# Whole-tile turns in the chunked recurrence, and an earlier product of key scores and values

### What does this kernel compute?

```python
def rwkv7_recurrence(r, decay, k, v, a, b):
    """S_t = S_{t-1} diag(decay_t) + (S_{t-1} a_t) b_t^T + v_t k_t^T ;  y_t = S_t r_t."""
    def step(s, inp):
        r_t, w_t, k_t, v_t, a_t, b_t = inp
        sa = jnp.einsum("bhvk,bhk->bhv", s, a_t)
        s = s * w_t[:, :, None, :] + sa[..., None] * b_t[:, :, None, :] + v_t[..., None] * k_t[:, :, None, :]
        y = jnp.einsum("bhvk,bhk->bhv", s, r_t)
        return s, y
    ...
```

### What was edited?

The turns are no longer made head by head. For each of four pairs of tiles one transpose of a whole tile (128 channels by 64 positions) goes to partitions 0 to 63 of one PSUM bank, and one matmul of the other tile with the identity goes to partitions 64 to 127. The values and the keys go to bank 4, b to bank 5. The copies out of PSUM read one bank. In the turned tiles, and with them in the scores, the heads of the second four tiles stand in another order (`natural`), and the products that read them index accordingly. `turn_v` and `turn_k` wait for less, `scores_k` for one more mask, and `rows_from_values` is issued ahead of the fifth join instead of behind it.

```diff
@@ -2548,6 +2548,7 @@
     QH, QW = KT // 2, KT // 2 * CH
     own = lambda i, p0: p0
     other = lambda i, p0: p0 if i < QH else HD - p0
+    natural = lambda i, p0: i if p0 == 0 else (i + QH) % KT
     quads = [(i, p0) for g in range(QH) for i in (g, QH + g) for p0 in (0, HD)]
     in_two = lambda off: sb(off, NH).rearrange("p (b t) -> p b t", b=2)
     two_by_head = lambda off: sb(off, NH).rearrange("p (b i t) -> p b i t", b=2, t=CH)
@@ -2569,6 +2570,10 @@
     def chunk_at(off, c, i, p0):
         t = off + i * TP + c * CH
         return A[p0:p0 + HD, t:t + CH]
+
+    def turned_at(off, i, p0):
+        q, c = other(i, p0), off + i % QH * P + p0
+        return A[q:q + HD, c:c + CH]
 
     UB, UW, FC, F_ = R_, T1 + FFN_K - 1, B_, K_
     HALF = FT // 2
@@ -2916,13 +2921,13 @@
         pe.wait_ge(S("prep_done"), KT)
         pe.wait_ge(S("wk_g"), 1)
 
-        def per_head(bank, part, out, *terms):
+        def per_head(bank, part, out, *terms, tile=lambda i, p0: i):
             for g in range(QH):
                 for j, (lhs, rhs) in enumerate(terms):
                     for i in (g, QH + g):
                         for p0 in (0, HD):
                             q, c = out(i, p0), part * QW + g * CH
-                            mm = pe.matmul(PS[q:q + HD, bank + i // QH, c:c + CH], lhs(i, p0), rhs(i, p0),
+                            mm = pe.matmul(PS[q:q + HD, bank + tile(i, p0) // QH, c:c + CH], lhs(i, p0), rhs(i, p0),
                                            start=(j == 0), stop=(j == len(terms) - 1))
             return mm
 
@@ -2931,15 +2936,15 @@
                 for j, (lhs, rhs) in enumerate(terms):
                     for i in (g, QH + g):
                         for p0 in (0, HD):
-                            mm = pe.matmul(PS[p0:p0 + HD, 6 + i // QH, g * CH:g * CH + CH], lhs(i, p0), rhs(i, p0),
+                            mm = pe.matmul(PS[p0:p0 + HD, 6 + natural(i, p0) // QH, g * CH:g * CH + CH], lhs(i, p0), rhs(i, p0),
                                            start=(first and g == 0 and j == 0), stop=not first, skip_group_check=True)
             return mm
 
         def scores(n, off, done):
             for i, p0 in quads:
-                c, t, q = i % QH * 2 * CH, i * TP + n * CH, other(i, p0)
+                c, t, q = i % QH * 2 * CH, natural(i, p0) * TP + n * CH, other(i, p0)
                 rows_and_keys = A[p0:p0 + HD, R_:R_ + 2 * (A_ - R_)].rearrange("p (g t) -> p g t", g=2)[:, :, t:t + CH]
-                mm = pe.matmul(PS[q:q + HD, 4 + i // QH, c:c + 2 * CH], chunk_at(off, n, i, p0), rows_and_keys,
+                mm = pe.matmul(PS[q:q + HD, 4 + i // QH, c:c + 2 * CH], chunk_at(off, n, natural(i, p0), p0), rows_and_keys,
                                start=True, stop=True)
             mm.then_inc(S(done), 1)
 
@@ -2950,26 +2955,29 @@
             scores(n, B_, "wk_sb")
 
         def scores_k(n):
+            pe.wait_ge(S("wk_mb"), 2 * n + 2)
             pe.wait_ge(S("wk_ve"), n + 1)
             scores(n, K_, "wk_sk")
 
-        def turn(n, off, part, done):
-            per_head(4, part, other, (lambda i, p0: chunk_at(off, n, i, p0), lambda i, p0: ident[p0:p0 + HD, p0:p0 + HD]))\
-                .then_inc(S(done), 1)
+        def turn(n, off, bank, done):
+            for g in range(QH):
+                pe.transpose(PS[0:HD, bank, g * P:g * P + P], at(off + g * TP + n * CH, CH), ident)
+                mm = pe.matmul(PS[HD:P, bank, g * P:g * P + P], at(off + (QH + g) * TP + n * CH, CH), ident,
+                               start=True, stop=True)
+            mm.then_inc(S(done), 1)
 
         def turn_v(n):
             pe.wait_ge(S("wk_x0"), n + 1)
             pe.wait_ge(S("wk_al1"), n + 1)
-            pe.wait_ge(S("wk_mb"), 2 * n + 2)
-            turn(n, V_, 0, "wk_tv")
+            pe.wait_ge(S("wk_mb"), 2 * n + 1)
+            turn(n, V_, 4, "wk_tv")
 
         def turn_b(n):
             pe.wait_ge(S("wk_mk"), 2 * n + 2)
-            turn(n, B_, 1, "wk_tb")
+            turn(n, B_, 5, "wk_tb")
 
         def turn_k(n):
-            pe.wait_ge(S("wk_be"), n + 1)
-            turn(n, K_, 0, "wk_tk")
+            turn(n, K_, 4, "wk_tk")
 
         def join(n, level):
             if level == 1:
@@ -3000,28 +3008,29 @@
                 pe.wait_ge(S("wk_oe"), c)
                 pe.wait_ge(S("wk_ga"), c)
             add_per_head(True, (lambda i, p0: score_at(W_MK[z], i, other(i, p0), 1),
-                                lambda i, p0: head_at(W_VT[z], i, other(i, p0)))).then_inc(S("wk_wv"), 1)
+                                lambda i, p0: turned_at(W_VT[z], i, p0))).then_inc(S("wk_wv"), 1)
 
         def rows_from_state(c):
             pe.wait_ge(S("wk_g"), c + 1)
             pe.wait_ge(S("wk_wv"), c + 1)
-            add_per_head(False, (lambda i, p0: chunk_at(A_, c, i, p0), lambda i, p0: head_at(W_G, i, p0)))\
+            add_per_head(False, (lambda i, p0: chunk_at(A_, c, natural(i, p0), p0), lambda i, p0: head_at(W_G, natural(i, p0), p0)))\
                 .then_inc(S("wk_w"), 1)
 
         def solved(c):
             pe.wait_ge(S("wk_we"), c + 1)
             pe.wait_ge(S("wk_xte"), JOINS * (c + 1))
-            per_head(6, 1, other, (lambda i, p0: head_at(W_XT[c % 2], i, p0), lambda i, p0: head_at(W_W, i, p0)))\
+            per_head(6, 1, other, (lambda i, p0: head_at(W_XT[c % 2], i, p0), lambda i, p0: head_at(W_W, natural(i, p0), p0)))\
                 .then_inc(S("wk_u"), 1)
 
         def outputs_from_state(c):
             pe.wait_ge(S("wk_ue"), c + 1)
-            add_per_head(True, (lambda i, p0: head_at(W_G, i, p0), lambda i, p0: chunk_at(R_, c, i, p0))).then_inc(S("wk_os"), 1)
+            add_per_head(True, (lambda i, p0: head_at(W_G, natural(i, p0), p0),
+                                lambda i, p0: chunk_at(R_, c, natural(i, p0), p0))).then_inc(S("wk_os"), 1)
 
         def outputs(c):
             z = c % 2
             pe.wait_ge(S("wk_os"), c + 1)
-            add_per_head(False, (lambda i, p0: head_at(W_VT[z], i, other(i, p0)), lambda i, p0: score_at(W_MK[z], i, other(i, p0), 0)),
+            add_per_head(False, (lambda i, p0: turned_at(W_VT[z], i, p0), lambda i, p0: score_at(W_MK[z], i, other(i, p0), 0)),
                          (lambda i, p0: head_at(W_U, i, other(i, p0)), lambda i, p0: score_at(W_MB[z], i, other(i, p0), 0)))\
                 .then_inc(S("wk_o"), 1)
 
@@ -3029,8 +3038,8 @@
             z = c % 2
             pe.wait_ge(S("wk_ke"), c + 1)
             pe.wait_ge(S("wk_be"), c + 1)
-            per_head(6, 1, own, (lambda i, p0: head_at(W_KT[z], i, other(i, p0)), lambda i, p0: head_at(W_VT[z], i, other(i, p0))),
-                     (lambda i, p0: head_at(W_BT[z], i, other(i, p0)), lambda i, p0: head_at(W_U, i, other(i, p0))))\
+            per_head(6, 1, own, (lambda i, p0: turned_at(W_KT[z], i, p0), lambda i, p0: turned_at(W_VT[z], i, p0)),
+                     (lambda i, p0: turned_at(W_BT[z], i, p0), lambda i, p0: head_at(W_U, i, other(i, p0))), tile=natural)\
                 .then_inc(S("wk_gp"), 1)
 
         g_rhs = lambda k, c0, cn: at(LO + (k + 1) * LW + 1 + c0, cn, 0, (P, 32)[k])
@@ -3073,11 +3082,11 @@
             turn_b(n)
             joined(n, 4)
             turn_k(n)
+            rows_from_values(n)
             join(n, 5)
             if n + 1 < NCH:
                 scores_b(n + 1)
             joined(n, 5)
-            rows_from_values(n)
             rows_from_state(n)
         g_up_tile(0)
         g_up_tile(1)
@@ -3271,6 +3280,10 @@
             act.wait_ge(S(ready), n + 1)
             nc.scalar.activation(in_two(dst), made_at(bank, part), ACT.Copy).then_inc(S(done), 1)
 
+        def turn_take(dst, bank, ready, n, done):
+            act.wait_ge(S(ready), n + 1)
+            nc.scalar.activation(sb(dst, NH), PS[:, bank, :], ACT.Copy).then_inc(S(done), 1)
+
         def turned_over(n, src, done):
             for p0 in (0, HD):
                 q = HD - p0
@@ -3306,13 +3319,13 @@
             if now:
                 chunk_take(W_U, 6, 1, "wk_u", c, "wk_ue")
             join_take(n, 1)
-            chunk_take(W_VT[n % 2], 4, 0, "wk_tv", n, "wk_ve")
+            turn_take(W_VT[n % 2], 4, "wk_tv", n, "wk_ve")
             join_take(n, 2)
             join_take(n, 3)
-            chunk_take(W_BT[n % 2], 4, 1, "wk_tb", n, "wk_be")
+            turn_take(W_BT[n % 2], 5, "wk_tb", n, "wk_be")
             if now:
                 outputs_take(c, "wk_ga")
-            chunk_take(W_KT[n % 2], 4, 0, "wk_tk", n, "wk_ke")
+            turn_take(W_KT[n % 2], 4, "wk_tk", n, "wk_ke")
             join_take(n, 4)
             join_take(n, 5)
             chunk_take(W_W, 6, 0, "wk_w", n, "wk_we")
```

### What does the profiler show before the change?

The page is one execution under the profiler, slowest core; times in us unless marked ns, Lnnn a source line. Parts: engine busy times, 40 slices in busy tenths (PEclk is TensorE's granted clock), DMA queues, the critical chain, the costliest instruction groups (busy, mean ns, idle before and its releaser), DMA issues. The chain is left out here.

```text
span 4097.9 us, 64251 instructions
## 1 busy us (share of the span) xinstructions
PE 3820.2 (93%) x27686; PEld 2540.4 (62%) x27686; DVE 1645.2 (40%) x2714; ACT 1053.5 (26%) x2220; POOL 807.7 (20%) x657
## 2 busy tenths in 40 slices
PE   8999977899999899989999799999989999979888
PEld 6777766687888666655555444444766688723322
DVE  2585765455444434446334300000535554411112
ACT  2112544312111223334211321121314341211111
POOL 2100012033550121212233101100322144300000
PEclk9999999999999899999999899999999999989999
DMA  3584300232233122010112499998220112399997
GB/s 116 180 304 165 87 26 4 90 121 96 84 90 85 54 72 70 27 42 21 53 51 103 177 399 410 410 412 354 81 90 27 42 49 105 121 376 426 427 427 306
DMA packets 196790, 673.79 MB, mean 164 GB/s; under 512 B 12174, under 2 KB 78414, under 8 KB 171678
## 3 DMA queue, kind: packets, MB, share of 16 engines
q1 hardware_dynamic: 190782, 649.76, 41.5%
q0 software_dynamic: 5728, 19.93, 1.6%
HBM read 647.50 MB, written 25.98 MB: 164 GB/s over the span
## 5 line engine op out<-in xcount | busy, mean ns | idle before, releaser
L559 PE MATMUL psum<-arena 128*128 128x264 f32 (+2 forms) x7120 | 1784.6, 413 | 14.2 <-DVE arena L627 6.5
L559 PEld LDWEIGHTS psum<-arena 128*128 128x128 f32 x7120 | 1350.0, 190 | 442.5 <-issue 11.3
L594 ACT ACTIVATE arena<-psum 128x256 f32<-128x256 f32 (+2 forms) x405 | 169.8, 419 | 930.4 <-PE psum L559 875.0
L1484 PE MATMUL psum<-arena 128*64 128x512 f32 x1536 | 345.3, 601 | 42.1 <-DMA arena<-in_w_e 39.1
L458 POOL TENSOR_TENSOR arena<-arena 128x512 f32<-128x512 f32 (+1 forms) x114 | 164.8, 1446 | 1016.2 <-PE psum L559 965.6
L1489 PE MATMUL psum<-arena 128*32 128x512 f32 x3072 | 347.6, 593 | 0.9 <-ACT arena L1851 0.7
L2439 DVE TENSOR_TENSOR arena<-arena,psum 128x512 f32<-128x512 f32 x32 | 22.0, 688 | 739.2 <-PE psum L1499 484.6
L1484 PEld LDWEIGHTS psum<-arena 128*64 128x64 f32 x1536 | 109.5, 138 | 264.5 <-issue 226.2
L386 PE MATMUL psum<-arena 128*128 128x265 f32 (+2 forms) x1120 | 256.9, 389 | 3.3 <-ACT arena L3187 3.3
L386 PEld LDWEIGHTS psum<-arena 128*128 128x128 f32 (+1 forms) x1120 | 210.2, 189 | 44.9 <-ACT arena L3187 3.7
L1489 PEld LDWEIGHTS psum<-arena 128*32 128x32 f32 x3072 | 98.5, 110 | 188.5 <-issue 172.0
(11 more groups left out here) (420 smaller groups left out, 4088.9 us busy)
## 6 DMA issues: line engine op xcount, KB each, us to landing
arena<-in_w_e SPq DMA_DIRECT2D x192, 2048.0 KB, 15.2
arena<-in_w_in SPq DMA_DIRECT2D x38, 2048.0 KB, 8.1
arena<-in_w_ada SPq DMA_DIRECT2D x24, 2048.0 KB, 11.7
arena<-in_ffn_up SPq DMA_DIRECT2D x22, 1024.0 KB, 7.6
arena<-in_w_branch SPq DMA_DIRECT2D x6, 2048.0 KB, 7.7
arena<-in_ffn_down SPq DMA_DIRECT2D x8, 1408.0 KB, 8.2
arena<-in_w_in SPq DMA_DIRECT2D x16, 512.0 KB, 4.4
arena<-in_w_out SPq DMA_DIRECT2D x4, 2048.0 KB, 7.8
```

The source lines that it names most:

```text
L559: mm = pe.matmul(PS[:, bank, 0:cn], loaded, moved, start=fresh and k == 0, stop=k == h - 1, skip_group_check=not fresh)
L594: nc.scalar.activation(dst, PS[:, c if made == M5 else a, 0:cn], ACT.Copy, scale=scale).then_inc(S("sv_cp"), 1)
L1484: mm = pe.matmul(PS[c * HD:c * HD + HD, b + (m > 0), :], x(kk), w[:, k, c * BW:c * BW + BW], start=(kk == 0), stop=(kk == KT - 1))
```

### What were the times without the change?

| what | before |
| --- | --- |
| time, median of 3 runs | 4096.24 us (4095.45 to 4096.84) |
| span of the profiled execution | 4097.9 us |
| TensorE matmul busy (PE) | 3820.2 us, 93%, x27686 |
| TensorE weight load busy (PEld) | 2540.4 us, 62% |
| VectorE busy (DVE) | 1645.2 us, 40% |
| ScalarE busy (ACT) | 1053.5 us, 26% |
| GpSimd busy (POOL) | 807.7 us, 20% |
| small 64x64 matmuls of the recurrence at L2925 | x4544, from 554.0 to 758.0 us |
| PE busy from 575 to 729 us | 109.7 us of 154.0, granted clock 1.00 |

### Did it help?

About level: a run takes 0.27% more time than it did.

| | before | changed |
| --- | --- | --- |
| time, median of 16 runs each | 4096.92 us (4090.53 to 4106.85) | 4110.57 us (4101.56 to 4120.11) |
| ratio to before, 95% interval | | 1.0027 (1.0017 to 1.0038) |
| span of the profiled execution | 4097.9 us | 4111.9 us |
| small matmuls of the recurrence, first to last start | 554.0 to 758.0 us | 553.5 to 773.7 us |
| records of TensorE matmuls | 27686 | 27146 |

The kernel became slower by 0.27%, 11 us by the ratio and 14 us by the medians. In the profiles the stage that was changed holds all of it and a little more: 220.2 us from the first to the last small matmul, against 204.0.

A forecast was written before the change was run, and what follows sets the result against it. The prediction took TensorE's instruction supply to bound the recurrence: 15.8 us saved by fewer records, less 3 us for the chain through VectorE and ScalarE, gave -13 us and 4083 us, between 4076 and 4091 us.

The forecast's parts named there:

- What bounds the stage: Recurrence, about 204 us: TensorE waits for instructions, one packet per 127 or so matmuls and weight loads, about every 3.7 us.
- What the removed records are worth: Turns of the recurrence: 540 fewer records, 4.25 packets at 3.71 us each, save 15.8 us if supply stays the limit.
- What a turn costs: Each turn in the recurrence: 0.9 us allowed against about 0.6 us before, as 128x64 matmuls overlap elsewhere.
- The extra mostly falls into time that is now a stop.: Recurrence: the extra 0.3 us a turn mostly falls into time when TensorE was stopped for instructions.
- strongest way to a slower end: Turns: stops don't follow the count, halves don't overlap; 0.7 us more in 27 turns, 4115 us; chance of slower 0.07.
- The sum: Whole kernel: 15.8 us saved, less 3 us for the chain through VectorE and ScalarE, gives -13 us.
- The earlier product and the looser waits: Recurrence: the values' product fills the gap ahead of the fifth join and shortens the tail; looser waits worth little.

### Why was the prediction wrong?

The main cause of the outcome is the order inside a turn, the step that brings positions onto the partitions. The new turn alternates float32 transposes with matmuls that use half of the array's columns; nothing overlaps across such a change, and each costs 0.13 us. A turn rose from 0.58 to 2.37 us. With the four transposes put ahead of the four matmuls, and nothing else altered, a turn took 1.57 us and the kernel 0.9979 of the time before (0.9968 to 0.9991) instead of 1.0027.

- **What bounds the stage.** The prediction said that TensorE waits for instructions there, a block for every 127 or so matmuls and their weight loads. That held. In the kernel before, stops of about 1 us came at every 127 matmuls; with 74 needless waits added to a chunk they came at every 119 to 121. In the changed kernel idle time under "issue" fell from 35.9 to 9.6 us between 576 and 735 us. The Trainium skill, on its page "Runtime: NRT & Kernel Launch", section "Instruction fetch mechanics", says that instructions come in 16 KiB blocks of 256 and that crossing a boundary is "mostly hidden". The trace agrees on the block (16 KB a packet, 127 matmuls with as many weight loads); here the crossing is not hidden, as each cost about 1 us.
- **What the removed records are worth.** 540 records were to give 15.8 us, at one block each 3.71 us; over 15 blocks, from 581.04 to 639.11 us, the spacing was 3.87 us, which would make it a little more. Without the change-overs a chunk at full clock fell from 22.5 us to 21.2 us (transposes first) or 21.1 us (all matmuls), 1.3 to 1.4 us, or 12 to 13 us over nine chunks. The timed ratios say 8.6 us, and 6.1 us with an interval that reaches no gain at all; with all matmuls only 432 records go. Right in kind, somewhat large in size, with the dearer turn of 1.02 or 1.57 us in these figures.
- **What a turn costs: the step that failed.** The prediction allowed 0.9 us a turn, from the way 128x64 matmuls overlap elsewhere in the program, and so +0.3 us a turn. That overlap is real between matmuls: with all eight products of a turn as matmuls it took 1.02 us, and the kernel 4088.80 us, inside the predicted range of 4076 to 4091 us. But a float32 transpose didn't take part in it. Four transposes at 0.11 us and eight passes at 0.11 us, one after another, are 1.3 us; eight changes at 0.13 us (seven inside the turn and one at its edge) bring it to 2.37 us. That is 1.8 us more than before in 27 turns, 48 us of TensorE at full clock where 8 were allowed. One more change lies ahead of a turn and outside the 2.37 us: the group before it started 0.63 us earlier (648.31 to 648.94 us), where 0.5 us is usual.
- **"The extra mostly falls into time that is now a stop."** True, and for much more than was planned. Six chunks at full clock took 135.8 us, against 134.9 us before: the turns' 5.4 us a chunk fell into the 5 to 6 us of stops, and used them up. It wasn't true of the first chunk: from 554 to 576 us the kernel before idled only 0.2 us under "issue", so no stops hid the turns there. With alternating turns in the first two chunks alone, the recurrence took 61.5 us up to the second update of the state by GpSimd (15 us of it at half clock), against 57.6 us before (17 us of it at half clock).
- **The prediction's strongest way to a slower end** named turns without overlap, at 1.3 us and 4115 us, but only together with stops that don't follow the count. The turns were worse than that and the stops did follow it; 4115 us lay near 4110.57 us by two errors of opposite sign.
- **The clock.** The sum had no term for it. At half clock a turn took 3.89 us. From the start of the recurrence to GpSimd's second update of the state, the changed kernel's profile has 38 us at half clock, against 17 us in the kernel before and 15 us in the one that alternated in the first two chunks alone. It took 71.7 us there, against 57.6 and 61.5 us. So of the 14 us by which its profile is longer than that of the kernel before, 9 to 10 go with the clock and 4 to 5 with the turns. That alternating lengthens the half clock is not shown: a second profile of the kernel before fell back to it as well, twice for 3.4 us.
- **How much of the timed difference is clock.** Runs at like clock can be compared. At a mean granted clock of 0.980 the three runs of the changed kernel took 4101.56 to 4102.98 us. Four runs with transposes first, at 0.979 to 0.982, took 4083.29 to 4087.58 us, and four of the kernel before beside them, at 0.980, 4093.46 to 4096.79 us. So at like clock the changed kernel is still about 7 us slower than before, and some 18 us slower than with transposes first, of the 21.6 us between the medians of all runs (4110.57 and 4088.97 us). 1.4 us a chunk, or 13 us, are seen at full clock; the other 5 us aren't assigned.
- **The earlier product and the looser waits** were to be worth little. The moved product alone gave a ratio of 1.0002 (0.9991 to 1.0012). The looser waits weren't tried alone.

### What carries over to other kernels?

When a bottleneck is the supply of instructions, fewer and larger ones do help, but price the new instruction from rows of its own kind and neighbours: an overlap seen between matmuls says nothing of a transpose among them. Group instructions by the array mode they use; moving four float32 transposes ahead of four half-width matmuls made a gain of a loss. And a stage's idle time is a fund that can be spent once: what a change frees there, a longer instruction can take back unseen.

### What did the runs show of the hardware?

- A change between a 128x64 float32 transpose and a 128x64 float32 matmul on the other column half cost 0.13 us at full clock, and one from 128x64 to 64x64 matmuls about 0.1 us. Two 128x64 matmuls on different halves started within 0.01 us of each other.
- TensorE stopped for about 1 us after every 127 matmuls with their weight loads where 32 of them take 0.6 us; waits count toward the same total (119 to 121 matmuls with 74 more instructions in a chunk).
- Waits on semaphores that were satisfied long before weren't free: with ten written ahead of each group of 16 matmuls, which the profile counts as five instructions, idle times of 0.15 to 0.30 us under "issue" came 38 times in 160 us instead of 6.
- A float32 transpose left one record and a float32 matmul two, at 0.11 us each for 128 columns.
- The half clock at the start of the stage, after an idle time of 4.59 us, lasted 13.7 to 30.7 us in eight profiles. The same program, profiled twice, had 20.5 us each time, and in one of the two later stretches of 3.4 us besides.
